# An expert-gather pipeline beside a decoder trunk: pace, rings and placement of the work in the slots

**Profiler page.** How to read it: one execution, slowest core, us unless ns; L and a number is a source line. 1 busy time by engine, 2 the same in 40 slices (tenths; PEclk the granted TensorE clock), 3 DMA queues, 4 the chain that set the end, 5 groups by cost and what they waited for, 6 DMA issues and landing times.

```text
span 3734.9 us, 30535 instructions
## 1 busy us (share of the span) xinstructions
PE 2760.0 (74%) x9204; PEld 1593.2 (43%) x9204; DVE 2341.2 (63%) x5290; ACT 689.3 (18%) x1758; POOL 2313.2 (62%) x2147
## 2 busy tenths in 40 slices
PE   8894399868786589776877479986878655555666
PEld 7683166434453246443455135643455322212222
DVE  1329765656489765556559956555548976666664
ACT  2310023313111112322111111332211111111111
POOL 0100676756665676767765677676666577777776
PEclk9787699889897799898899789998889889999888
DMA  5021799878897999988988799987889789999999
GB/s 187 34 74 63 265 411 389 312 264 327 309 373 248 332 382 411 344 301 332 346 333 319 269 364 409 377 316 265 304 326 369 250 315 405 409 409 410 409 409 347
DMA packets 311025, 1187.53 MB, mean 318 GB/s; under 512 B 34512, under 2 KB 34512, under 8 KB 298064
## 3 DMA queue, kind: packets, MB, share of 16 engines
q0 software_dynamic: 294912, 1073.87, 76.5%
q1 hardware_dynamic: 15952, 111.72, 7.8%
HBM read 1183.36 MB, written 2.10 MB: 317 GB/s over the span
## 4 chain that ended last, share of the span: by engine, by line
PE 30%; POOL 21%; DMA 21%; DVE 18%; issue 9%; ACT 1%; DVEq 0%; ACTq 0%; SPq 0%; POOLq 0%
DMA v_rows<-expert_v,idx 18%; PE acc L721 14%; POOL u_rows L1445 10%; POOL v_rows L1458 10%; PE bank L437 5%; PE bank L428 4%; DVE u_rows L1340 4%; DVE arena L994 4%; DMA u_rows<-expert_u,idx 2%; DVE arena L1241 1%; DVE acc_v L1360 1%; DVE arena L1233 1%; DVE arena L1245 1%; DVE arena L1270 1%; PE bank L520 1%
## 5 line engine op out<-in xcount | busy, mean ns | idle before, releaser
L721 PE MATMUL acc<-v_rows,diag 128*128 128x512 f32 x3072 | 1657.1, 677 | 890.0 <-DMA v_rows<-expert_v,idx 709.3
L1340 DVE CUSTOM_DVE_ANT_0 u_rows<-u_rows,h 128x1024 f32<-128x1024 f32 x1024 | 1257.8, 1235 | 957.6 <-DMA u_rows<-expert_u,idx 953.2
L1445 POOL DMA_INDIRECT u_rows<-expert_u,idx x1024 | 1123.3, 1097 | 594.8 <-issue 287.7
L1458 POOL DMA_INDIRECT v_rows<-expert_v,idx x1024 | 1125.1, 1099 | 413.3 <-issue 253.2
L721 PEld LDWEIGHTS acc<-v_rows,diag 128*128 128x128 f32 x3072 | 604.8, 212 | 1717.0 <-issue 1381.3
L985 ACT ACTIVATE diag<-consts,wgt 128x128 f32<-128x128 f32 x768 | 285.4, 395 | 987.9 <-PE acc L721 753.3
L428 PE MATMUL bank<-HT,w_ring 128*128 128x256 f32 x1792 | 412.2, 386 | 2.1 <-DVE HT L994 2.1
L428 PEld LDWEIGHTS bank<-HT,w_ring 128*128 128x128 f32 x1792 | 347.9, 195 | 89.3 <-issue 44.9
L1360 DVE SCALAR_TENSOR_TENSOR acc_v<-v_rows,wgt,acc_v 128x1024 f32<-128x1024 f32 x248 | 318.4, 1284 | 88.3 <-DMA v_rows<-expert_v,idx 83.6
L437 PE MATMUL bank<-w_ring,HT 128*128 128x256 f32 (+1 forms) x1280 | 275.1, 370 | 0.0
L437 PEld LDWEIGHTS bank<-w_ring,HT 128*128 128x128 f32 x1280 | 235.6, 190 | 54.5 <-issue 27.3
(11 more groups left out here) (188 smaller groups left out, 1840.8 us busy)
## 6 DMA issues: line engine op xcount, KB each, us to landing
w_ring<-weights SPq DMA_DIRECT2D x100, 1024.0 KB, 7.9
u_rows<-expert_u,idx POOLq DMA_INDIRECT x1024, 7.4
v_rows<-expert_v,idx POOLq DMA_INDIRECT x1024, 7.4
X<-in_x SPq DMA_DIRECT2D x2, 1024.0 KB, 6.0
out<-X SPq DMA_DIRECT2D x4, 512.0 KB, 7.2
params<-parameters SPq DMA_DIRECT2D x2, 924.0 KB, 9.0
consts<-constants SPq DMA_DIRECT2D x1, 749.5 KB, 6.2
```

The source lines that it names most:

```text
L721: last = T.matmul(acc[:, at_h], diag[:, i % DIAG_RING], v_rows[:, t % V_RING, at_h], start=(at_t == 0), stop=(at_t == LAST_TENSOR))
L1340: made(V.tensor_tensor_reduce(out=rows_u, in0=rows_u, in1=h2[:, b % 2], scale=1.0, scalar=0.0, op0=ALU.mult, op1=ALU.add, accum_out=dots[: ...
L1445: pool.indirect_dma_start(out=u_rows[:, s % U_RING, :], out_offset=None, in_=u_dram, in_offset=bass.IndirectOffsetOnAxis(ap=idx[:, (n - 1) ...
L1458: pool.indirect_dma_start(out=v_rows[:, t % V_RING, :], out_offset=None, in_=v_dram, in_offset=bass.IndirectOffsetOnAxis(ap=idx[:, t // PE ...
```

**Timings so far.**

| what | value |
|---|---|
| time, median of 3 runs (lowest, highest) | 3725.34 us (3723.16, 3730.29) |
| the profiled execution's own time, and its span | 3736.66 us, 3734.9 us |
| busy: TensorE, VectorE, GpSimd, ScalarE | 2760.0, 2341.2, 2313.2, 689.3 us |
| expert gathers | 1073.87 of 1187.53 MB |
| chain that ended last: PE, POOL, DMA, DVE, issue | 30, 21, 21, 18, 9% |
| GpSimd idle before `tensor_scalar` of a norm (L1377), whole span | 257.7 us, 257.3 of it on ScalarE |
| the same for the line's sm_rs within 500 to 1100 us | 46.3 us, 4 times, longest 18.5 us |
| VectorE waiting for u rows within 500 to 1100 us | 195.6 us, 108 times |
| TensorE waiting for v rows within 500 to 1100 us | 76.5 us, 32 times |
| one v sum on TensorE (4 matmul records) within 500 to 1100 us | 3.43 us for two |

**Computes.**

```python
    h = rms_norm(x, norm1_w[l]); proj = h @ w_in[l]
    ...
    mixed = jnp.concatenate([y_ssd, y_sb, y_nsa], axis=-1) @ w_out[l]
    x = x + mixed
    x = x + peer_ffn(rms_norm(x, norm2_w[l]), peer_w_q[l], peer_sub_keys[l], peer_u[l], peer_v[l])

def peer_ffn(h, w_q, sub_keys, u_tab, v_tab):      # in blocks of 128 tokens
    q = (xb @ w_q).reshape(Tb, PEER_HEADS, 2, half)
    s = jnp.einsum('thpd,pkd->thpk', q, sub_keys)
    sv, si = lax.top_k(s, PEER_TOPK)
    cand = sv[:, :, 0, :, None] + sv[:, :, 1, None, :]
    cv, ci = lax.top_k(cand.reshape(Tb, PEER_HEADS, PEER_TOPK * PEER_TOPK), PEER_TOPK)
    i1 = jnp.take_along_axis(si[:, :, 0, :], ci // PEER_TOPK, axis=-1)
    i2 = jnp.take_along_axis(si[:, :, 1, :], ci % PEER_TOPK, axis=-1)
    eidx = i1 * N_KEYS + i2
    g = jax.nn.softmax(cv, axis=-1)
    u = u_tab[eidx]; v = v_tab[eidx]
    a = jax.nn.gelu(jnp.einsum('thkd,td->thk', u, xb), approximate=False)
    return jnp.einsum('thk,thkd->td', g * a, v)
```

**Patch.** The rings of u and v rows grow from 5 to 6 and that of the diagonals from 3 to 5; the lag of the v rows goes from 18 to 20 slots. ScalarE writes each diagonal two slots earlier than the slot of its v sum. GpSimd runs its trunk part four slots later than the other engines. VectorE's routing round is cut into three phases, with other costs, and the slots of the phases are laid out anew over slots 22 to 253 of a step. VectorE's v sums go straight into X (acc_v is gone), and h2 is made for one block at a time, from a copy of the norm's weights that is loaded by itself (n2w_wide). Which sums are VectorE's stays every fourth.

```diff
--- before.py
+++ after.py
@@ -34,12 +34,21 @@
 PAIR = 2 * P
 PER_STEP = 2 * SLOTS
 GATHERS = STEPS * PER_STEP
-U_RING, V_RING, DIAG_RING = 5, 5, 3
-LAG = TOPK + 2
-V_SHARE = 4
-BY_VECTOR = [s % V_SHARE == V_SHARE - 1 for s in range(SLOTS)]
-FIRST_VECTOR = BY_VECTOR.index(True)
-LAST_TENSOR = max(s for s in range(SLOTS) if not BY_VECTOR[s])
+U_RING, V_RING, DIAG_RING = 6, 6, 5
+LAG = TOPK + 4
+
+DIAG_LEAD, POOL_LAG = 2, 4
+
+TRUNK_AT, DONE_AT = LAG + 2, PER_STEP - 3
+
+
+def of_vector(t):
+
+    return t % 4 == 3
+
+
+BY_VECTOR = [of_vector(t) for t in range(GATHERS)]
+VECTOR_SUMS = [0, *(int(n) for n in np.cumsum(BY_VECTOR))]
 
 CONST, PARAM = {}, {}
 
@@ -162,7 +171,10 @@
     for j in range(9):
         tail += [(f"o{j}", 3.45 * (j < 8), .4 * (j > 0))]
     tail += [("n2a", 0, 0), ("n2b", 0, 0), ("n2c", 0, 0), ("n2t0", 1.8, 0), ("n2t1", 1.8, 0), ("n2e0", 0, 1.3), ("n2e1", 0, 1.3)]
-    tail += [(f"r{k}", 3.9 if k < 16 else .3, 5.6 if k >= 4 else 0) for k in range(23)]
+    for k in range(23):
+        tail.append((f"r{k}", 3.9 if k < 16 else .3, 1.9 if k >= 4 else 0))
+        if k >= 4:
+            tail += [(f"r{k}b", 0, 2.2), (f"r{k}c", 0, 2.6)]
     tail += [("g0", 0, .4), ("g1", 0, 0), ("g2", 0, 1.2)]
     return head + middle + cmp_ + att + tail
 
@@ -170,7 +182,15 @@
 PHASES = phases()
 ORDER = {name: i for i, (name, *_) in enumerate(PHASES)}
 assert len(ORDER) == len(PHASES)
-WORK = np.cumsum([max(work) + .5 for _, *work in PHASES])
+
+
+def slots():
+
+    work = np.array([max(cost) + .5 for _, *cost in PHASES])
+    return TRUNK_AT + (np.cumsum(work) - work) / work.sum() * (DONE_AT - TRUNK_AT)
+
+
+SLOT_OF = slots()
 
 
 PER = dict(sq1=1, rs1=1, diag1=2, carry=1, conv=8, xbc=8, dtp=1, dt_log=1, dtA=1, acs=1, ed=1, sb_ln=4, softplus=4, x_dt=2, x_dec=2,
@@ -189,7 +209,8 @@
             return ctx.enter_context(nc.sbuf_tensor(name, shape, dt))
 
         consts = sb("consts", [P, max(hi for _, hi in CONST.values())])
-        params = sb("params", [P, max(hi for _, hi in PARAM.values())])
+        few = PARAM["n2w_wide"][0]
+        params, n2w_wide = sb("params", [P, few]), sb("n2w_wide", [P, D])
 
         def const(name):
             lo, hi = CONST[name]
@@ -205,9 +226,9 @@
         HT = sb("HT", [P, KT, PAIR])
         dg = sb("dg", [P, 8, P])
 
-        h2 = sb("h2", [P, 2, D])
+        h2 = sb("h2", [P, D])
         u_rows, v_rows = sb("u_rows", [P, U_RING, D]), sb("v_rows", [P, V_RING, D])
-        diag, acc_v = sb("diag", [P, DIAG_RING, P]), sb("acc_v", [P, D])
+        diag = sb("diag", [P, DIAG_RING, P])
         dots, gel, wgt = (sb(n, [P, 2, SLOTS]) for n in ("dots", "gel", "wgt"))
         idx = sb("idx", [P, 2, PER_STEP], u32)
         g = sb("g", [P, 2, PER_STEP])
@@ -382,18 +403,11 @@
 
         def before(v):
 
-            whole, rest = divmod(v, SLOTS)
-            vector = whole * sum(BY_VECTOR) + sum(BY_VECTOR[:rest])
-            return v - vector, vector
+            return v - VECTOR_SUMS[v], VECTOR_SUMS[v]
 
         def phase_after(n, slot):
 
-            lo, hi = (n - 1) * PER_STEP + LAG + 2, n * PER_STEP - 3
-            if slot < lo:
-                return -1
-            if slot >= hi:
-                return len(PHASES) - 1
-            return int((WORK <= WORK[-1] * (slot - lo + 1) / (hi - lo)).sum()) - 1
+            return int((SLOT_OF <= slot - (n - 1) * PER_STEP).sum()) - 1
 
 
         def tensor_tracks(pe, n):
@@ -710,7 +724,7 @@
                     run = Phases(tensor_tracks(pe, n))
                 t = s - LAG
                 at_t = t % SLOTS
-                if t >= 0 and not BY_VECTOR[at_t]:
+                if t >= 0 and not BY_VECTOR[t]:
                     i = before(t)[0]
                     if at_t == 0 and t:
                         pe.wait_ge(sig("x_done"), t // SLOTS)
@@ -719,7 +733,7 @@
                     for half in range(2):
                         at_h = slice(half * 512, (half + 1) * 512)
                         last = T.matmul(acc[:, at_h], diag[:, i % DIAG_RING], v_rows[:, t % V_RING, at_h],
-                                        start=(at_t == 0), stop=(at_t == LAST_TENSOR))
+                                        start=(at_t == 0), stop=(t == max(q for q in range(t - at_t, t - at_t + SLOTS) if not BY_VECTOR[q])))
                     made(last, "v_used")
                 if n < STEPS:
                     run.upto(phase_after(n, s))
@@ -975,8 +989,8 @@
                     if s > 2 * SLOTS:
                         act.wait_ge(sig("weights"), s // TOPK - 2 * PEER_H)
                     made(S.activation(gel[:, b % 2, at_s:at_s + TOPK], dots[:, b % 2, at_s:at_s + TOPK], ACT.Gelu), "gelu")
-                t = s - LAG
-                if t >= 0 and not BY_VECTOR[t % SLOTS]:
+                t = s - LAG + DIAG_LEAD
+                if 0 <= t < GATHERS and not BY_VECTOR[t]:
                     i = before(t)[0]
                     act.wait_ge(sig("weights"), t // TOPK + 1)
                     if i >= DIAG_RING:
@@ -1213,7 +1227,7 @@
 
             picks = vector_picks
 
-            def top16(rows, others=()):
+            def top16(rows, others):
 
                 others = list(others)
 
@@ -1235,15 +1249,16 @@
                 for i, (src, work, values, indices) in enumerate(rows):
                     last(i)
                     step(i, V.max_index(indices[:, 0:8], values[:, 0:8], src))
+                yield
+                for i, (src, work, values, indices) in enumerate(rows):
+                    last(i)
+                    step(i, V.match_replace(work, values[:, 0:8], src, -3.0e38))
                 other(1)
                 for i, (src, work, values, indices) in enumerate(rows):
                     last(i)
-                    step(i, V.match_replace(work, values[:, 0:8], src, -3.0e38))
-                other(2)
-                for i, (src, work, values, indices) in enumerate(rows):
-                    last(i)
                     step(i, V.max(values[:, 8:16], work))
-                other(2)
+                other(1)
+                yield
                 for i, (src, work, values, indices) in enumerate(rows):
                     last(i)
                     step(i, V.max_index(indices[:, 8:16], values[:, 8:16], work))
@@ -1286,7 +1301,12 @@
                         chain(tt(cand.rearrange("p (i j) -> p i j", i=TOPK), over(sv[:, h % 2, 0, b], TOPK),
                                  sv[:, h % 2, 1, b].unsqueeze(1).to_broadcast([P, TOPK, TOPK]), ALU.add))
                         rows.append((cand, cand_w, cv[:, b, h], ci[:, h % 2, b]))
-                    top16(rows, decoded(*divmod(c - 1, 2)) if 0 <= c - 1 < 2 * PEER_H else ())
+                    parts = top16(rows, decoded(*divmod(c - 1, 2)) if 0 <= c - 1 < 2 * PEER_H else ())
+                    next(parts)
+                    yield f"r{k}b"
+                    next(parts)
+                    yield f"r{k}c"
+                    next(parts, None)
                     if m < 2 * PEER_H:
                         h, half = divmod(m, 2)
                         made(V.tensor_copy(sif[:, h % 2, half], si[:, h % 2, half]), "top")
@@ -1322,22 +1342,22 @@
                 if s % PER_STEP == 0 and n < STEPS:
                     run = Phases(vector_tracks(dve, n, chain))
                 if s < GATHERS:
-                    if s % PER_STEP == 0:
+                    b, at_s = divmod(s, SLOTS)
+                    if at_s == 0:
                         m = n - 1
                         dve.wait_ge(sig("rs5"), nth(m, "rs5", 1))
                         dve.wait_ge(sig("gate"), nth(m, "gate", 1))
+                        dve.wait_ge(sig("n2w_in"), 16 * (m // PAIRS + 1))
                         if s:
                             dve.wait_ge(sig("u_used"), s)
-                        for b in range(2):
-                            made(V.scalar_tensor_tensor(h2[:, b], X[:, m % PAIRS * 2 + b], sm["rs5"][:, b:b + 1], param("n2w_wide"),
-                                                        ALU.mult, ALU.mult), "h2")
-                        dve.wait_ge(sig("h2"), nth(m, "h2", 2))
-                    b, at_s = divmod(s, SLOTS)
+                        made(V.scalar_tensor_tensor(h2[:], X[:, b % BLOCKS], sm["rs5"][:, b % 2:b % 2 + 1], n2w_wide[:],
+                                                    ALU.mult, ALU.mult), "h2")
+                        dve.wait_ge(sig("h2"), b + 1)
                     dve.wait_ge(sig(f"u_in{s % U_RING}"), 16 * (s // U_RING + 1))
                     if at_s == 0 and b >= 2:
                         dve.wait_ge(sig("gelu"), (b - 1) * PEER_H)
                     rows_u = u_rows[:, s % U_RING, :]
-                    made(V.tensor_tensor_reduce(out=rows_u, in0=rows_u, in1=h2[:, b % 2], scale=1.0, scalar=0.0, op0=ALU.mult,
+                    made(V.tensor_tensor_reduce(out=rows_u, in0=rows_u, in1=h2[:], scale=1.0, scalar=0.0, op0=ALU.mult,
```

(33 more changed lines are left out.)

**Estimate beforehand.** VectorE was taken to limit the routing of three shared steps, the DMA queues the last step. With pace near even, 37 us in each of three steps, less 5 us, gave about 105 us: 3620 us, range 3540 to 3705 us.

**Effect.** The kernel now needs 6.4% less time.

The kernel after takes 3495.5 us (median of 9 runs, 3476.04 to 3503.6) against 3731.26 us (median of 10, 3714.65 to 3747.59) for the kernel before: a ratio of 0.9363, 95% interval 0.9338 to 0.9388, or 236 us less. The forecast was 3620 us with a range of 3540 to 3705 us; the direction held, the size did not.

What follows compares the result with a forecast made beforehand.

Steps and rivals of the forecast that it cites:

- Half of GpSimd's wait visible, 25 us a step: Shared steps: four slots of delay take away most of GpSimd's 46 us wait for ScalarE's squares, half visible: 25 us a step.
- The forecast sum for all of the stalls: Shorter stalls in the shared steps: 25 and 12 us, together 37 us in each of three steps.
- the longer end: Last step, alone: the lag of 20 slots for 18 adds about 5 us.
- Cutting the routing, rings of six and diagonals ahead, 12 us a step together: Shared steps: routing in thirds, rings of six and diagonals ahead bridge bursts of VectorE and ScalarE, estimated at 12 us.
- The pace alone near even: Shared steps: longer routing costs 30 us; 19 slots fewer in the other phases give 25 to 49 us back.
- The lower bound of 1.3 us: Phases outside the routing: least worth of a slot, its v sums on TensorE, against 2.56 us of DMA time.
- VectorE bounds the routing: Routing stretch of a shared step: VectorE is the limit, 177 of 200 us busy, while TensorE and the queues fall back.
- the last step is at the queues' limit: Last step, alone: share 1.03 at 409 GB/s; nothing in the diff shortens its 2.56 us per slot, 701 us.
- The strongest way to the other side: Shared steps: longer routing costs 30 us each, in-order waits give nothing back; 3815 us at worst, chance of slower 0.11.

**Why the prediction missed the size.**

The kernel went from 3731 to 3495.5 us, 236 us less; 3620 us had been forecast, with 3540 as the lower bound.

**Main cause.** The gain lies in the three stretches in which gathers and trunk run together before the routing: 615 us became 508 us a step, while no engine's busy time changed by more than about a hundredth (VectorE 2341 to 2333 us, TensorE 2760 to 2727). The largest single part is GpSimd's delay: with the delay alone taken out of the new kernel it takes 3599 us, 104 us more, and GpSimd waits 149 us for squares and sums of the norms instead of 14 us with no gather issued. The granted clock of the shared steps is the same 0.91 in both. With the rings, the lag and the diagonals alone put back it takes 3563 us (68 us more), with the old pace alone 3562 us (66 us more). That these three add up to 238 of 236 us is chance: they leave out 55 us that other parts of the change bring, and count twice what delay and buffers bring only together. Added one after the other, the other parts brought 55 us, the pace 43 us and delay and buffers together 132 us, 230 us from the 3725.6 us that the kernel before took beside the first of these.

**Half of GpSimd's wait visible, 25 us a step: too small in the full change.** The forecast was that four slots of delay remove most of GpSimd's wait for the norms and that half of it shows in the time. It is 35 us a step, or 104 of 135 us. With the old buffers the half was right: the same delay removed 139 us of waits and brought 64 us (3628 to 3563 us), against 75 forecast. What was missed is that the parts multiply. With five row buffers and three diagonals not made ahead, 66 us of the removed waits came back as GpSimd's waits for free row buffers, with the deeper ones 31 us. Delay and buffers together brought 132 us (3628 to 3495.5), each alone 64 and 29. The forecast sum for all of the stalls, less the longer end, was about 105 us, so this step accounts for some 27 us of the miss.

**Cutting the routing, rings of six and diagonals ahead, 12 us a step together: one part brings nothing and the others were undersized.** With the round in one piece the kernel takes 3490 us, so the cut brings nothing. The diagonals (32 us) and the row buffers with the lag (36 us) bring 23 us a step beside the delay, and 29 us in all without it. The excess over the 12 us is part of the same 27 us.

**The pace alone near even: this failed.** The forecast set 30 us a step paid in the longer routing against 25 to 49 us back for 19 slots fewer before it. The 30 us were right: 192 to 223 us with the pace alone changed. The price of a slot before the routing was put between TensorE's 1.3 us and the DMA's 2.56 us; measured with the rest of the change in place, 19 slots fewer took 52 us less, 2.7 us a slot. That is the DMA's price: that stretch runs at a queue share of 0.97, and the 2.56 us, measured at a share of 1.03, are 2.7 us at 0.97 (an estimate from these two shares). Without delay and buffers, at shares of 0.92 and 0.91, it was still 2.5 us a slot (592 us for 180 slots to 545 us for 161); why a slot returns almost its DMA time where the queues had room is not shown. The lower bound of 1.3 us, which pulled the estimate down to break-even, was not near the price in either setting. Net 22 us a step, 66 us in all; 43 us without delay and buffers. In these 66 us, and in the 68 us of the buffers, a granted clock of 0.90 instead of 0.91 in the shared steps has a part that was not separated.

**A term was left out.** The kernel with the cut at the old pace, the v sums into X, h2 by block and the new laying out of the phases, and nothing else of the change, takes 3671 us, 55 us less than before (interval 38 to 86 us). The forecast had nothing for these. A v sum costs 1284 ns in either form, so the arithmetic is not the source. GpSimd waits 119 us for the norms in its shared steps instead of 170 us; whether the new rule for the slots or the buffers' dependences bring that and the rest stays open, and no run separates them.

Together these are the miss: 27 us of stalls, 43 us of pace (its worth without delay and buffers) and 55 us left out make the 125 us between 3620 and 3495.5 us. In another order of adding the parts the split would be another.

**What held.** VectorE bounds the routing (212 of 223 us busy after), the last step is at the queues' limit and did not move (700 and 701 us, 409 GB/s), and two slots more of lag cost about 1 us at the end, where 5 had been set. The strongest way to the other side, that the longer routing is paid and nothing comes back, did not happen: the routing did get 35 us longer a step, and 107 us came back before it; with the pace alone changed it was 30 us against 52.

**What to carry to other kernels.**

An engine that issues the transfers in program order should not be the first to meet a dependence on slower work. Let it run its share of the other work a few slots late, within what its buffers hold ahead (here four slots with rings of six; other delays were not run), and let the wait fall on an engine whose own wait stops no transfer. Where phases are spread over slots by costs, look at the transfer queues on both sides of the boundary: shares of 0.97 and 0.96 were better here than 0.97 and 0.87, and a slot moved out of the fuller stretch returned about its transfer time (2.5 to 2.7 us). Price a delay and a deeper buffer together; one alone shows a fraction (64 and 29 us alone, 132 together).

**What the runs showed of the hardware.**

A dot product of VectorE that takes 1.2 us elsewhere took 4.76 us where three GpSimd products of 1.05 us ran beside it. The timeline of the kernel after:

```profile
655.37 4.76 DVE L1360 CUSTOM_DVE_ANT_0 u_rows<-u_rows,h 128x1024 f32<-128x1024 f32 x1 [0.20 <-DMA u_rows<-expert_u,idx]
656.00 1.06 POOL L1419 TENSOR_TENSOR arena<-arena,sm_dt 128x512 f32<-128x512 f32 x1
656.99 1.05 POOL L1420 TENSOR_TENSOR arena<-arena,params 128x512 f32<-128x512 f32 x1
657.99 1.05 POOL L1422 TENSOR_TENSOR arena<-arena,sm_ed 128x512 f32<-128x512 f32 x1
659.20 1.79 POOL L1462 DMA_INDIRECT u_rows<-expert_u,idx  x1 [0.16 <-issue]
...
660.06 1.21 DVE L1360 CUSTOM_DVE_ANT_0 u_rows<-u_rows,h 128x1024 f32<-128x1024 f32 x1
```

The three GpSimd products take 3.04 us from the start of the first to the end of the last, and the dot product ends 1.09 us after them, about its own length later. In the kernel before, the like one took 4.13 us and also ended 1.09 us after the last of three such products. Only four dot products of either kernel are longer than 1.5 us, and each of the eight ends 1.08 or 1.09 us after a GpSimd product does. Beside one of them, of 1.65 us, the next GpSimd product took 2.02 us instead of 1.04, so the wait can fall on either engine. The Trainium skill, "SBUF — State Buffer", section "SBUF: two separate sides", says that VectorE, in an operation with two inputs in SBUF, and a GpSimd operation that reads SBUF contend for one port pair, that the one that starts first holds it for its whole instruction, and that the other "fully blocks". The trace agrees in that the dot product made hardly any progress until the three were done. That the first to start wins it does not show: the dot product's record starts 0.63 us before the first of the three. With four long dot products in either kernel it has no share in the difference.
